# A two-layer trunk on eight cores: scores in one pass over 16 heads, or in two passes of eight with wide products between the key tiles

## Chip, cores and metric

One Trainium2 chip, all 8 NeuronCores, each with the same program on its own tokens. The metric is the device time of the slowest core in microseconds.

## The reference

512 tokens of width 2048 pass two residual layers, each behind an RMS norm. The layer that the change touches is stick-breaking attention with 16 heads of 128:

```
q, k, v, gate = split(xn @ w_in, 4)
z = q . k * scale                      per head, strictly earlier tokens only
between = reverse cumsum of log_sigmoid(-z), without the own term
a = exp(log_sigmoid(z) + between)
x = x + ((a @ v) * silu(gate)) @ w_out
```

The second layer is a short gated convolution, `(b * conv(c * u) * silu(gate)) @ w_out`. All is float32.

## The kernel before

Each core owns 64 tokens (four blocks of 16) and carries two halo tokens ahead of each block, 72 columns (`Q`) in all. It never forms k and v. For attention it multiplies the scaled queries of a head with the key weights ("absorbed keys", `absorb`, L1028 to L1040), and the result with x (`scores`, L1042). Behind the softmax-like weights it sums x with them (`weighted_x`, L1104) and multiplies the sum with the value weights (`output_tiles`, L1131). The contraction over the 2048 columns of x goes in 16 tiles (`KT`).

Two kinds of product occur. A **native** one takes a 128x128 tile of float32 weights as the stationary operand and 72 columns as the moving one; the trace shows two records for it. A **wide** one (`wide`, L953) takes 72 tokens as stationary and 512 columns of weights as moving, with both operands split in a high and a low part: three products a tile. The low part costs VectorE a subtraction (`w_low`, L301) and the high part ScalarE a cast (`w_high`, L394), each per half piece (`HALVES`, eight halves of two tiles to a group of 512 columns). Scores and `weighted_x` also work on high and low parts, three products each.

Weights come in pieces of 1 MB through SP's queue, in the order that `load_order` writes out, into a ring of 6 slots, later of 6 + 8 + 2. SP waits in that order for each slot's last reader (L352), so everything behind a waiting load waits too. The x tiles for the scores (256 KB each) stand in the same queue (L363) with three buffers, and four loads of 1 MB bring x token by token (L366); it is squared, scaled and split once on ScalarE and VectorE (L427, L432, L670) and kept for the values.

The order of TensorE's work is written out (L1166 to L1195): four groups of wide queries; 16 key tiles, each with three chunks of 6, 5 and 5 heads, absorbing one tile ahead of the scores; eight native gates, with the sums over later tokens (`later_sums`) between them; then the value tiles, with two groups of wide gates between the heads. Between scores and `later_sums` VectorE masks (`z_mask`, L676) and ScalarE takes abs, exp and ln (L437 to L445). ScalarE and VectorE have written-out orders of their own, and each engine works strictly in its order. Behind attention come the output projection (L1200), the second layer and its projection, untouched apart from slots.

## Time and profile before

| | us |
|---|---|
| median of 3 runs (lowest to highest) | 649.48 (649.37 to 649.98) |
| the profiled execution | 649.27 |
| its span, slowest core | 647.6 (644.2 to 647.6 over the cores) |
| TensorE busy | 623.1 (96%) |
| VectorE busy | 340.5 (53%) |
| ScalarE busy | 294.8 (46%) |
| DMA, mean over the span | 276 GB/s, 178.65 MB |

The span runs from the first to the last instruction on the slowest core; the time includes what lies around it. A matmul's end is modelled, and records of neighbours overlap, so lengths are read from start to start. PE is TensorE, PEld its weight loads, DVE VectorE, ACT ScalarE, SPq and ACTq the queues that issue DMAs.

### The profile page before, as it was taken

To read this page: it belongs to the slowest core of one execution; us is meant where nothing else is said; L and a number is where in the kernel's file an instruction comes from. 1 tells how busy PE (TensorE), PEld (TensorE's weight loads), DVE (VectorE), ACT (ScalarE), POOL (GpSimd) and SP (SyncE) were. 2 spreads that over 40 slices of the span, in tenths; PEclk is the share of its full clock that TensorE was granted. 3 is DMA by queue.
4 is the path that set the end of the run, shared out by engine and by line. 5 is a ranking of instruction groups with operands and counts; after the bars stand their busy time and mean duration, and the time that the engine had idled before them with its cause. 6 is when DMAs were issued, how large, how long until landed. Compare 5 with 4: busy or idle time off the path is not lost.

```text
span 647.6 us, 10132 instructions; the slowest of 8 cores (644.2 to 647.6 us)
## 1 busy us (share of the span) xinstructions
PE 623.1 (96%) x4366; PEld 552.6 (85%) x4366; DVE 340.5 (53%) x446; ACT 294.8 (46%) x354; POOL 1.2 (0%) x9
## 2 busy tenths in 40 slices
PE   6999999999999999999999999999999999999785
PEld 5655999999999999998999965689999999998553
DVE  4787433355464242222322379973664654554996
ACT  4664325545438242222222277753444444244574
POOL 0000000000000000000000000000000000000000
PEclk8899999999999999999999999999999999999699
DMA  8999999776329851789979599999999999999993
GB/s 251 327 336 335 315 309 320 191 176 215 132 72 306 278 190 42 231 249 275 306 243 300 183 309 336 340 333 335 337 325 333 334 341 348 320 329 345 332 343 113
DMA packets 30591, 178.65 MB, mean 276 GB/s; under 512 B 3212, under 2 KB 7436, under 8 KB 9996
## 3 DMA queue, kind: packets, MB, share of 16 engines
q1 hardware_dynamic: 30176, 177.29, 84.7%
q10 hardware_dynamic: 372, 0.73, 0.4%
q8 instruction: 34, 0.56, 0.4%
q14 instruction: 9, 0.07, 0.0%
HBM read 177.48 MB, written 0.52 MB: 275 GB/s over the span
## 4 chain that ended last, share of the span: by engine, by line
PE 69%; DMA 19%; DVE 6%; ACT 3%; SPq 1%; issue 1%; ACTq 0%; DVEq 0%
PE ps L963 14%; DMA late_ring<-w_wide 11%; PE ps L1057 10%; PE ps L1162 10%; PE ps L1119 9%; DMA ring<-w_wide 9%; PE ps L1038 8%; PE ps L1138 8%; PE ps L976 6%; DVE w_low L301 4%; PE ps L1085 2%; PE ps L1073 1%; ACT w_high L394 1%; SPq L358 1%; ACT softplus_sb L441 0%
## 5 line engine op out<-in xcount | busy, mean ns | idle before, releaser
L301 DVE TENSOR_TENSOR w_low<-ring,w_high 128x1024 fp32r<-128x1024 f32 x94 | 112.4, 1219 | 79.7 <-ACT w_high L394 79.6
L394 ACT CAST w_high<-ring 128x1024 fp32r<-128x1024 f32 x94 | 95.5, 1046 | 88.0 <-PE ps L963 42.9
L301 DVE TENSOR_TENSOR w_low<-late_ring,w_high 128x1024 fp32r<-128x1024 f32 x66 | 78.5, 1220 | 50.1 <-ACT w_high L394 50.0
L394 ACT CAST w_high<-late_ring 128x1024 fp32r<-128x1024 f32 x66 | 66.9, 1046 | 65.6 <-PE ps L976 32.8
L1057 PE MATMUL ps<-qp,x_halves 128*128 128x288 f32 (+2 forms) x528 | 78.3, 297 | 0.0
L1138 PEld LDWEIGHTS ps<-u,ring 128*128 128x128 f32 x512 | 68.6, 191 | 3.0
L1057 PEld LDWEIGHTS ps<-qp,x_halves 128*128 128x128 f32 x528 | 69.1, 190 | 0.1
L1138 PE MATMUL ps<-u,ring 128*128 128x72 f32 x512 | 66.9, 266 | 0.0
L1119 PE MATMUL ps<-a,x_split 128*128 128x180 f32 (+5 forms) x432 | 63.3, 303 | 0.0
L665 DVE SCALAR_TENSOR_TENSOR qp<-ps,prm,qp 128x360 fp32r<-128x360 f32 (+1 forms) x48 | 29.6, 618 | 63.8 <-ACT qp L421 63.8
L1038 PE MATMUL ps<-q_scaled,ring 128*128 128x72 f32 x512 | 62.8, 271 | 0.1
L1038 PEld LDWEIGHTS ps<-q_scaled,ring 128*128 128x128 f32 x512 | 61.8, 192 | 0.4 <-issue 0.2
L1119 PEld LDWEIGHTS ps<-a,x_split 128*128 128x128 f32 x432 | 60.9, 190 | 1.3 <-ACT u L472 0.3
L421 ACT ACTIVATE qp<-ps,prm 128x360 fp32r<-128x360 f32 (+1 forms) x48 | 27.9, 582 | 71.3 <-PE ps L1038 71.3
L1162 PEld LDWEIGHTS ps<-x_gained,late_ring 128*128 128x128 f32 x480 | 55.7, 192 | 1.2
L1162 PE MATMUL ps<-x_gained,late_ring 128*128 128x72 f32 x480 | 55.2, 274 | 0.0
L976 PE MATMUL ps<-w_high,x_split 128*128 128x512 f32 x128 | 53.3, 416 | 0.7 <-DVE w_low L301 0.7
L976 PE MATMUL ps<-w_low,x_split 128*128 128x512 f32 x128 | 50.3, 393 | 0.0
L1162 PEld LDWEIGHTS ps<-x_gained,ring 128*128 128x128 f32 x416 | 48.2, 192 | 0.9
L963 PE MATMUL ps<-w_high,xq_high 128*72 128x512 f32 x96 | 40.6, 423 | 7.8 <-DVE w_low L301 6.7
L1162 PE MATMUL ps<-x_gained,ring 128*128 128x72 f32 x416 | 47.9, 274 | 0.0
L963 PE MATMUL ps<-w_high,xq_low 128*72 128x512 f32 x96 | 40.0, 417 | 0.0
(131 smaller groups left out, 720.6 us busy)
## 6 DMA issues: line engine op xcount, KB each, us to landing
ring<-w_wide SPq DMA_DIRECT2D x47, 1024.0 KB, 15.7
late_ring<-w_wide SPq DMA_DIRECT2D x33, 1024.0 KB, 23.0
ring<-w_k SPq DMA_DIRECT2D x16, 1024.0 KB, 14.3
ring<-w_v SPq DMA_DIRECT2D x16, 1024.0 KB, 13.6
late_ring<-w_n SPq DMA_DIRECT2D x15, 1024.0 KB, 24.5
ring<-w_n SPq DMA_DIRECT2D x13, 1024.0 KB, 23.3
ring<-w_g SPq DMA_DIRECT2D x8, 1024.0 KB, 10.1
last_a<-w_wide SPq DMA_DIRECT2D x6, 1024.0 KB, 28.3
```

What stands on the lines that cost most here:

```text
L301: return engine.tensor_tensor(wl[:, n % SPLITS, :], raw_part(w, i), wh[:, n % SPLITS, :].bitcast(F32), ALU.subtract)
L394: nc.scalar.copy(wh[:, n % SPLITS, :], raw_part(w, i)).then_inc(w_hi, 1)
L421: nc.scalar.activation(qp[:, kt % 2, 0, columns], ps[:, BANKS_QP[unit % 2], 0:width], ACT.Copy, scale=prm[:, G_AT + kt:G_AT + kt + 1]).the ...
L665: nc.vector.scalar_tensor_tensor(qp[:, kt % 2, 1, columns], ps[:, BANKS_QP[unit % 2], 0:width], prm[:, G_AT + kt:G_AT + kt + 1], qp[:, kt ...
L963: last = nc.tensor.matmul(ps[0:Q, bank, :], (xs_low if product == 1 else xs_high)[:, kt, :], (wl if product == 2 else wh)[:, n % SPLITS, c ...
L976: last = nc.tensor.matmul(ps[0:2 * OWN, bank, :], xs[:, kt, :], part[:, n % SPLITS, WIDE * k:WIDE * (k + 1)], start=kt == 0 and part is wh ...
L1038: last = nc.tensor.matmul(ps[:, BANKS_QP[unit % 2], Q * (h - h0):Q * (h - h0 + 1)], slot(("k", kt, 0))[:, P * h:P * (h + 1)], q_s[:, h, :] ...
L1057: last = nc.tensor.matmul(by_head(z_bank(t, h0, h1, bank, c0), h1 - h0), x, q[:, h0:h1, Q - SEEN[t]:Q], start=kt == 0 and product == 0 and ...
L1085: last = nc.tensor.matmul(ps[:, BANKS_NG[j], Q * (i % GROUP):Q * (i % GROUP + 1)], weights[:, kt, :], xq[:, kt, :], start=kt == 0, stop=kt ...
L1119: nc.tensor.matmul(to, xl if product == 1 else xh, by_head(a_[:, int(product == 2), z_columns(t, h0, h1)], h1 - h0), start=t == TB - 2 and ...
L1138: last = nc.tensor.matmul(ps[:, BANK_O + c, Q * (h - h0):Q * (h - h0 + 1)], slot(("v", kt, 0))[:, P * h:P * (h + 1)], u[:, kt % 2, Q * h:Q ...
L1162: last = nc.tensor.matmul(ps[:, BANKS_NATIVE[stage % STAGES], Q * i:Q * (i + 1)], weights[:, kt, :], x1g[:, kt, :], start=kt == 0, stop=kt ...
```

## The change

It splits the 16 heads into two passes of eight (`PASSES`, `HALF`). The key loop has 32 steps, 16 a pass, each with two units of four heads; the key weights are laid out so that a piece of 1 MB serves two steps of a pass. Query groups 0 and 1 are made ahead of the loop. Query groups 2 and 3 and the gates 0 and 1 are made inside it, one wide product between every two native ones (`wide_part` in `absorb`), six a step. Three gate groups are wide and one is native; gate 2 lies between the heads of the first value tiles. Scores have five chunks a pass instead of eleven for all heads. The softplus of pass 0 is worked out during pass 1. The weights a take the tokens' scale, so x is no longer scaled.

x is no longer kept: each tile comes once per pass and once more for the values (`x_v`), from ScalarE's queue, with two buffers; 12 MB in place of 8. Squares of x are summed tile by tile (`xk_square`, `add_squares`) and over partitions at step 15 (`token_sums`). The ring has 13 slots, with three more behind attention, and slots are handed out in the order of release.

```diff
+PASSES = 2
+HALF = HEADS // PASSES
+UNITS = HALF // GROUP
+TILES = PASSES * KT
...
+ZH_AT = tuple(HALF * sum(SEEN[t + 1:]) for t in range(TB))
+ZH = HALF * sum(SEEN)
+Z_CHUNKS = ((0, 0, GROUP, 0, 0), (0, GROUP, HALF, 1, 0), (3, 0, HALF, 1, GROUP * SEEN[0]), (1, 0, HALF, 2, 0), (2, 0, HALF, 3, 0))
 Z_PRODUCTS = 3 * len(Z_CHUNKS)
+CHAINS = ((0, 0, ZH), (1, 0, ZH_AT[0]), (1, ZH_AT[0], ZH))
+ABS_DONE, EXP_DONE, LN_DONE = (1, 4, 6), (2, 5, 7), (3, 8, 9)
+A_TILES = (2, 1, 0, 3)
...
-SLOTS = 6
-LATE_SLOTS = HALVES
-LAST_SLOTS = 2
-LATE_KT = KT // LATE_SLOTS
+SLOTS = 13
+LAST_SLOTS = 3
 SPLITS = 4
 AHEAD = range(SPLITS)
 BEHIND = range(SPLITS, HALVES)
-WIDE_GATES = 2
+WIDE_GATES = 3
 NATIVE_GATES = GROUPS - WIDE_GATES
-X_RAW, X_SPLIT = 3, 3
+X_BUFFERS = 2
...
+BANKS_WIDE = (6, 7)
+BANK_SSQ = 0
+BANK_RSB0 = 1
+BANKS_QP = (4, 5)
+BANK_NG = 4
 BANK_U = 0
 BANK_O = 3
-BANK_G = 6
-BANK_GT = 7
+BANK_LAST_0 = 5
 BANK_LAST = 7
+BANK_SSQ_T = 6
...
+LEAD = 3
+Z_READ = TILES // 2 - 1
+SOFTPLUS_AT = Z_READ + 2
+GATE0_AT = Z_READ + 8
+GATE2_AT = 8
...
-    early = [what for w in range(W_Q, W_GATE) for what in wide(w)]
-    gates = [what for w in range(W_GATE, W_OUT0) for what in wide(w)]
-    for kt in range(KT):
-        early += [("k", kt, 0)] + (gates[0:2] if kt == KT - 3 else [])
-    early += [("g", i, 0) for i in range(GROUP * NATIVE_GATES)] + gates[2:4]
+    early = wide(W_Q) + wide(W_Q + 1)
+    for g in range(TILES // 2):
+        early += [("k", g, 0), ("wide", W_Q + 2 + g // PIECES, g % PIECES)]
+    gates = wide(W_GATE + 2)
+    early += [("g", 0, 0), ("g", 1, 0), gates[0], ("g", 2, 0), ("g", 3, 0)]
...
     for kt in range(KT):
...
-    return order + [(what, cycle[n % len(cycle)]) for n, what in enumerate(late)]
+        early.append(("v", kt, 0))
+        if kt % 2 == 0 and kt // 2 + 1 < len(gates):
+            early.append(gates[kt // 2 + 1])
+
+    order, released, free = [], 0, list(range(SLOTS))
+    for what in early + late:
+        if not free:
+            if order[released][0] == ("v", KT - 2, 0):
+                free += [SLOTS, SLOTS + 1]
+            free.append(order[released][1])
+            if order[released][0] == ("v", KT - 1, 0):
+                free.append(SLOTS + 2)
+            released += 1
+        order.append((what, free.pop(0)))
+    return order
...
+            def x_load(n):
+
+                wait(act, xk_lo, n - X_BUFFERS + 1)
+                wait(act, xk_squared, min(n - X_BUFFERS + 1, KT))
+                act.dma_start(xr[:, n % X_BUFFERS, :], x_k[n % KT] if n < TILES else x_v[n - TILES]).then_inc(xk_landed[n % X_BUFFERS], 16)
+
+            def xk_high(n):
+
+                act.wait_ge(xk_landed[n % X_BUFFERS], 16 * (n // X_BUFFERS + 1))
+                if n < TILES + X_BUFFERS:
+                    wait(act, scored, n - X_BUFFERS + 1)
+                else:
+                    act.wait_ge(u_done, n - X_BUFFERS - TILES + 1)
+                nc.scalar.copy(xs[:, n % X_BUFFERS, 0, :], xr[:, n % X_BUFFERS, :]).then_inc(xk_hi, 1)
+
+            def xk_square(n):
+
+                wait(act, sums_added, n - 1)
+                nc.scalar.activation((acc if n == 0 else sqk)[:, :], xr[:, n % X_BUFFERS, :], ACT.Square).then_inc(xk_squared, 1)
...
+            def a_high(t):
+
+                act.wait_ge(s_done, PASSES)
+                act.wait_ge(a_exp, 3 if t == 0 else 2)
+                nc.scalar.activation(a_tile(t, 0), zm_tile(t), ACT.Copy, scale=rs_t[:, t:t + 1]).then_inc(a_hi, 1)
...
             root(0, Q, 1)
...
+            for n in range(HALVES, HALVES * UNITS):
                 w_high(n)
+                if n in (HALVES * UNITS - 4, HALVES * UNITS - 2):
+                    x_load((n - HALVES * UNITS + 4) // 2)
+            w_high(HALVES * UNITS)
+            w_high(HALVES * UNITS + 1)
             qp_high(0, 0)
             xk_high(0)
+            xk_square(0)
             qp_high(0, 1)
...
+            x_load(2)
+            w_high(HALVES * UNITS + 2)
+            for n in range(TILES):
+                xk_high(n + 1)
+                if n + 1 < KT:
+                    xk_square(n + 1)
+                if n + 1 < TILES:
+                    qp_high(n + 1, 0)
+                x_load(n + 3)
+                w_high(HALVES * UNITS + LEAD + n)
+                if n + 1 < TILES:
+                    qp_high(n + 1, 1)
+                if n == Z_READ:
                     root(1, P, TB)
...
+                if n == SOFTPLUS_AT:
+                    softplus_abs(0)
+                if n == SOFTPLUS_AT + 1:
+                    softplus_exp(0)
+                if n == SOFTPLUS_AT + 2:
+                    softplus_ln(0)
+                if n == SOFTPLUS_AT + 4:
+                    softplus_high(0)
+                if n == GATE0_AT:
+                    gate_silu(0)
             softplus_abs(1)
             softplus_exp(1)
...
+            softplus_abs(2)
+            softplus_exp(2)
             softplus_ln(1)
...
+            softplus_ln(2)
             softplus_high(1)
+            softplus_high(2)
+            w_high(HALVES * UNITS + LEAD + TILES)
             weights_exp(0)
...
             weights_exp(1)
...
+            a_high(A_TILES[0])
+            weights_exp(2)
+            for t in A_TILES[1:]:
+                a_high(t)
+            xk_high(TILES + 1)
+            x_load(TILES + 3)
+            gate_silu(1)
             native_silu(0)
...
             for kt in range(KT):
 
...
+                if kt < HALVES - SPLITS or kt >= KT - SPLITS:
+                    w_high(HALVES * (W_GATE + 2) + SPLITS + kt - (KT - HALVES if kt >= KT - SPLITS else 0))
+                if kt == GATE2_AT:
+                    gate_silu(2)
                 u_scale(kt, 0)
                 u_scale(kt, 2)
...
+                if kt + 2 < KT:
+                    xk_high(TILES + kt + 2)
+                if kt + 4 < KT:
+                    x_load(TILES + kt + 4)
+                if kt == KT - 4:
+                    act.wait_ge(gate_t, WIDE_GATES)
                     act.dma_start(x1[0:Q, :], x_own).then_inc(own_landed, 16)
...
+            for i in range(HALVES):
+                w_low(HALVES + i)
+                if i == 2:
+                    q_scale(0)
+                if i == 3:
+                    copy_scales(0, BANK_RSB0)
+                if i == 4:
+                    q_copy(0)
+            w_low(HALVES * UNITS)
+            q_scale(1)
+            w_low(HALVES * UNITS + 1)
             qp_low(0, 0)
+            q_copy(1)
             xk_low(0)
             qp_low(0, 1)
...
+            w_low(HALVES * UNITS + 2)
+            for n in range(TILES):
+                if n == Z_READ:
+                    q_copy(3)
+                xk_low(n + 1)
+                if n + 1 < KT:
+                    add_squares(n + 1)
+                if n == Z_READ:
+                    dve.wait_ge(ssq_done, 1)
+                    inverse_rms(1, ps[:, BANK_SSQ_T, 0:TB], rs_t[:, :])
+                if n + 1 < TILES:
+                    qp_low(n + 1, 0)
+                w_low(HALVES * UNITS + LEAD + n)
+                if n == Z_READ:
+                    dve.wait_ge(mask_landed, 16)
+                    dve.wait_ge(scored, KT)
+                    for chunk in Z_CHUNKS:
+                        z_mask(0, *chunk)
+                if n + 1 < TILES:
+                    qp_low(n + 1, 1)
+                if n == HALVES - 1:
+                    q_scale(2)
+                if n == HALVES + 1:
+                    q_copy(2)
+                if n == Z_READ - 1:
+                    q_scale(3)
+                if n == SOFTPLUS_AT + 3:
+                    softplus_sum(0)
+                if n == SOFTPLUS_AT + 5:
+                    softplus_low(0)
+                if n == GATE0_AT + 2:
+                    gate_copy(0)
+            dve.wait_ge(scored, TILES)
+            for chunk in Z_CHUNKS[2:] + Z_CHUNKS[0:2]:
+                z_mask(1, *chunk)
+            softplus_sum(1)
+            softplus_sum(2)
+            subtract_first()
+            softplus_low(1)
+            softplus_low(2)
+            w_low(HALVES * UNITS + LEAD + TILES)
+            dve.wait_ge(s_done, 2)
+            subtract_sums(1, 2)
+            subtract_sums(1, 1)
+            subtract_sums(1, 3).then_inc(d_done, 1)
+            subtract_sums(1, 0).then_inc(d_done, 1)
+            for n, t in enumerate(A_TILES):
+                a_low(n, t)
...
+            def wide_part(n, m0=0, m1=3 * PART_KT):
+
+                w, i = divmod(n, HALVES)
+                if i == 0 and m0 == 0:
+                    if w < W_GATE + UNITS:
+                        pe.wait_ge(q_ready, w - 1)
+                    else:
+                        pe.wait_ge(gate_copied, 1)
+                    if w == W_GATE:
+                        pe.wait_ge(rs_steps, RS_STEPS + 1)
+                wide(w, i, BANKS_WIDE[w % 2], xqh, xql, m0, m1)
+
+            def absorb(n, c):
+
+                pass_, kt = divmod(n, KT)
+                if c == 0 and kt % 2 == 0:
+                    wait_landed(pe, ("k", n // 2, 0))
+                if kt == 0:
+                    pe.wait_ge(q_ready, UNITS * pass_ + c + 1)
+                wait(pe, qp_lo, UNITS * (n - 1) + c + 1)
+                for i in range(GROUP):
+                    h = HALF * pass_ + GROUP * c + i
+                    m = P * (HALF * (kt % 2) + GROUP * c + i)
+                    last = nc.tensor.matmul(ps[:, BANKS_QP[c], Q * i:Q * (i + 1)], slot(("k", n // 2, 0))[:, m:m + P], q_s(h), start=True, stop=True)
+                    if i == GROUP - 1:
+                        last.then_inc(qp_ready, 1)
+                    else:
+                        wide_part(HALVES * UNITS + n, 3 * c + i, 3 * c + i + 1)
...
+            def token_sums():
+
+                pe.wait_ge(q_ready, 3)
+                pe.wait_ge(sums_added, KT - 1)
+                for t in range(TB):
+                    last = nc.tensor.matmul(ps[:, BANK_SSQ_T, t:t + 1], acc[:, P * t:P * (t + 1)], ones[:, 0:1].bitcast(F32), start=True, stop=True)
+                last.then_inc(ssq_done, 1)
...
+            queries(0)
+            queries(1)
             absorb(0, 0)
...
+            queries_transposed(1)
             absorb(0, 1)
...
+            for n in range(TILES):
+                if n == HALVES:
+                    queries_transposed(2)
+                if n == Z_READ:
+                    token_sums()
+                    queries_transposed(3)
+                if n == GATE0_AT + 1:
+                    gates_transposed(0)
+                if n == Z_READ:
+                    absorb(n + 1, 0)
+                    scores(n, 0)
+                    scores(n, 1)
+                    absorb(n + 1, 1)
+                    absorb(n + 2, 0)
+                    absorb(n + 2, 1)
+                elif n == Z_READ + 1 or n == TILES - 1:
+                    scores(n, 0)
+                    scores(n, 1)
+                else:
+                    for c in range(UNITS):
+                        absorb(n + 1, c)
+                        scores(n, c)
+            native_gate(0)
             later_sums(0)
...
+            native_gate(1)
+            native_gate(2)
             later_sums(1)
...
+            native_gate(3)
+            wide_part(HALVES * (W_GATE + 2))
+            wide_part(HALVES * (W_GATE + 2) + 1)
             weighted_x(0)
...
+            gates_transposed(1)
             for kt in range(1, KT):
                 weighted_x(kt)
                 output_tiles(kt - 1)
...
+                if kt == GATE2_AT + 1:
+                    gates_transposed(2)
```

## Rows read from the trace of the kernel before

**Rows 1.** The page: busy time of the engines, and GB/s in 40 slices of 16.2 us.
```profile
PE 623.1 (96%) x4366; PEld 552.6 (85%) x4366; DVE 340.5 (53%) x446; ACT 294.8 (46%) x354; POOL 1.2 (0%) x9
...
GB/s 251 327 336 335 315 309 320 191 176 215 132 72 306 278 190 42 231 249 275 306 243 300 183 309 336 340 333 335 337 325 333 334 341 348 320 329 345 332 343 113
```

**Rows 2.** The chain of waits in order of time: start us, us, what.
```profile
520.55 32.24 DMA late_ring<-w_wide
```

**Rows 3.** Windows: length, busy us (instructions) of each engine, granted clock, DMA share, GB/s.
```profile
65.30:190.40 125.10, 124.96 (x1045) 124.71 (x1044) 54.51 (x80) 55.14 (x81) 0.00 (x0) 1.00 0.72 213
...
372.00:423.00 51.00, 50.28 (x228) 31.30 (x227) 45.76 (x52) 40.24 (x49) 0.00 (x0) 1.00 1.00 328
```

**Rows 4.** PE timeline at the stage borders: start us, us, engine, line, operation, out<-in.
```profile
190.41 17.98 PE L1085 MATMUL ps<-xq,ring 128*128 128x72 f32 x160
...
229.03 3.95 PE L1119 MATMUL ps<-a,x_split 128*128 128x216 f32 x27
...
371.82 0.43 PE L963 MATMUL ps<-w_high,y_high 128*72 128x512 f32 x1
```

**Rows 5.** The chain of waits within one key tile of the loop.
```profile
93.02 1.29 PE ps L1038 x12
94.31 1.51 PE ps L1057 x11
...
96.89 1.30 PE ps L1057 x11
...
99.26 1.53 PE ps L1057 x11
```

**Rows 6.** PE timeline: first of the six wide products that end at 229.03.
```profile
227.60 0.43 PE L963 MATMUL ps<-w_high,xq_high 128*72 128x512 f32 x1
```

**Rows 7.** PE timeline: value tiles with and without wide products between the heads.
```profile
355.64 0.78 PE L1138 MATMUL ps<-u,ring 128*128 128x72 f32 x6
...
359.69 0.56 PE L1138 MATMUL ps<-u,ring 128*128 128x72 f32 x4
...
360.32 3.96 PE L1119 MATMUL ps<-a,x_split 128*128 128x216 f32 x27
...
364.51 3.69 PE L1138 MATMUL ps<-u,ring 128*128 128x72 f32 x32
368.03 0.42 PE L983 MATMUL ps<-ident,gate 72*128 72x72 f32 x4
```

**Rows 8.** PE timeline: transposes of query group 1.
```profile
45.17 0.41 PE L983 MATMUL ps<-ident,q_tok 72*128 72x72 f32 x4
```

**Rows 9.** ACT timeline: high parts, among them the first of the tenth piece.
```profile
39.89 1.05 ACT L394 CAST w_high<-ring 128x1024 fp32r<-128x1024 f32 x1 [0.38 <-PE ps L963]
```

**Rows 10.** The page's costliest groups: count, busy us, mean ns, idle before.
```profile
L301 DVE TENSOR_TENSOR w_low<-ring,w_high 128x1024 fp32r<-128x1024 f32 x94 | 112.4, 1219 | 79.7 <-ACT w_high L394 79.6
...
L665 DVE SCALAR_TENSOR_TENSOR qp<-ps,prm,qp 128x360 fp32r<-128x360 f32 (+1 forms) x48 | 29.6, 618 | 63.8 <-ACT qp L421 63.8
...
L421 ACT ACTIVATE qp<-ps,prm 128x360 fp32r<-128x360 f32 (+1 forms) x48 | 27.9, 582 | 71.3 <-PE ps L1038 71.3
```

**Rows 11.** DVE timeline: first and last of the six rms steps, and the eleven z_mask.
```profile
131.49 0.16 DVE L615 TENSOR_SCALAR small<-small 128x4 f32<-128x4 f32 x1
...
132.73 0.16 DVE L625 TENSOR_TENSOR small<-small 128x4 f32<-128x4 f32 x1
...
190.88 4.46 DVE L676 SCALAR_TENSOR_TENSOR z_masked<-ps,small,mask_sb 128x216 f32<-128x216 f32 x11
```

**Rows 12.** ACT timeline: a table load.
```profile
208.21 1.28 ACT L454 ACT_TABLE_LOAD   x1
```

**Rows 13.** DMA issues on ScalarE's queue: count, KB each, median us from issue to landing.
```profile
mask_sb<-mask ACTq DMA_DIRECT2D x1, 90.0 KB, 9.9
prm<-params ACTq DMA_DIRECT2D x1, 48.0 KB, 2.8
```

550 lines of the change are left out of this document (210 added, 340 removed).

## The prediction

> **What bounds the kernel now.** I read the page first. TensorE is busy for 96% of the span, so little waiting is to be had, and the DMA rate falls far below its level only between the eighth and the 23rd slice [rows 1]. The chain of waits then says what sets the end: behind 520 us a single 32 us stretch of it is a transfer of weights [rows 2]. The windows agree: from 372 us on the DMA engines are full, at 328 GB/s, while over the key loop they have a share of 0.72 [rows 3]. So the kernel has two parts. Up to the end of attention (371.8 us, first product of the output projection) [rows 4] TensorE sets the pace. Behind it the weights do.
>
> That second part starts with a full ring. Both load orders let 14 late pieces go out by the last value tile: with 13 slots the FIFO of the new order reaches them at the same events (v13, the last u_done, v14). What remains, 82 pieces of 1 MB, takes the same time from there. Hence each microsecond by which attention ends later or earlier is passed on whole: end = end of attention + 275.8 us in this execution (647.6 - 371.8), and 1.7 us lie around the span (649.27). The sum below is made against this execution, which stands 0.2 us under the median of 649.48.
>
> **Stages before.** Key loop to 190.4, then native gates and sums to 229.0, values to 371.8 [rows 4]. One key tile costs 3.4 us of absorbing (16 heads, e.g. 1.29 for six) and 1.51 + 1.30 + 1.53 = 4.34 us of scores; the loop's 125.1 us over 16 tiles is 7.8 each [rows 3, 5].
>
> **The price of a wide product.** Alone, six wide products take 1.4 us, 0.23 each [rows 4, 6]. Between native ones: a value tile's 16 heads with six wide products run from 355.64 to 360.32, 4.68 us; without them from 364.51 to 368.03, 3.52 us. So one costs 1.16 / 6 = 0.19 us. Two heads and one wide product (359.69 to 360.32) take 0.63, less 2 x 0.22 again 0.19 [rows 7]. The new pattern has one head between two wide products. The trace has none such. Its bounds: 0.23 (nothing hidden), and 0.12 if one of the head's two weight loads (0.22 / 2 = 0.11) vanished wholly under the wide product. I take 0.19, from the two-head row, the nearest.
>
> **Part by part, TensorE up to the end of attention.**
>
> 1. Start. The first two query groups end at 41.0: the transposes of group 1 stand at 45.17 behind three halves of 1.4 us of group 2 [rows 8]. Before, groups 2 and 3 follow, at the DMA's pace. Now the key loop begins. Its first wide product needs the tenth piece; before, ScalarE cast from that piece at 39.9 [rows 9]. Two x tiles (0.5 MB) now come in between, so about 40.5; the high part takes 1.05 and the low part 1.22 [rows 10], so 42.8, 1.6 us of idle. On VectorE q_scale, w_low, qp_low and q_copy(1) then stand in a row ahead of absorb(0,1), another 1.7. Start: 3.3 us idle.
>
> 2. Loop. Per step n: 8 heads x 0.22 = 1.75, six wide 6 x 0.19 = 1.14, together 2.89; scores 15 instead of 16.5 products for half the heads at the same columns: 9 of 288 columns at 0.137 (1.51 / 11) [rows 5], 3 of 432 at 0.19 (somewhat less than in proportion), 3 of 144 at 0.11 (a weight load, half a head), 2.13 us. 32 steps x 5.02 = 160.6. ScalarE has casts, squares, two qp and a wide half, 3.7 us a step, VectorE 3.6: both are hidden, if their order holds. One late qp_low at the first step: 0.7.
>
> 3. What the passes add on TensorE's own queue: token sums 0.9 and three sets of transposes 1.3. The transposes of queries 2 and 3 wait for qp and q_scale queued ahead on VectorE: 0.8. At n = 15 the first wide product waits for the first step of the rms chain, behind q_copy(3) and xk_low: 1.2.
>
> 4. Change of pass. TensorE ends scores(15) and absorb(16,1), 1.44 us, and wants absorb(17,0), whose bank needs qp_low(16,0). On VectorE that stands behind the rms chain, which waits for ScalarE's root, which stands behind qp_high(16,1): 1.44 + 0.58 [rows 10], root 0.2, the chain's other steps 1.2 (before, 131.49 to 132.89) [rows 11], qp_low 0.5, so ready 3.85 us after scores(15), idle 2.4. Then absorb(17,1) needs qp_low(16,1), which stands behind w_low(34) (1.22) and five z_mask (11 took 4.46, so 2.3 to 2.5) [rows 11]: ready at 8.1, idle 2.8. Together 5.2 us. The next scores read no earlier bank, so nothing is queued twice.
>
> 5. Gate 0 at n = 23: a table load of 1.28 [rows 12] and the silu of some 0.6 stand behind qp_high(24,1) while only 1.07 us of scores cover them: 1.4 idle. The softplus of pass 0 (1440 columns, three functions with two table loads) fits into the 1.3 us that ScalarE has free per step; without that cover it would cost 7.
>
> Key loop ends at 41.0 + 3.3 + 160.6 + 0.7 + 2.2 + 2.0 + 5.2 + 1.4 = 216.4 (before 190.4).
>
> 6. Gap. Before 38.6 us. Four native gates of 3.6 (17.98 / 5) [rows 4] go, -14.4; one more wide half comes, +1.4; the sums have 56 products for 66 and the 0.8 us wait goes: 23.9. The softplus of pass 1 (864 and 576 columns) must be done after gate 0, the first sums and two more gates, 14.2 us; my chain gives 14.0, so it is covered with nothing to spare. The remaining exp and splits end 2 us ahead of their use.
>
> 7. Values. Before 142.8. Eight tiles lose their wide products (8 x 1.16) and gate_half(1) goes (1.4): 132.2. New on ScalarE ahead of u_scale(0): x_load(35), a table load, gate_silu(1), native_silu, w_high(52). weighted_x(1) waits for it: 2.3. Total 134.5. The x tiles have two tiles of time, 15 us, to land.
>
> Sum: 216.4 + 23.9 + 134.5 = 374.8, 3.0 us later than 371.8. Time: 649.3 + 3.0 = **652.3 us**.
>
> **The x loads.** They leave SP's queue, where they stood behind waits for slots, for ScalarE's (0.4 us of issue each, in the 3.7). Buffers fall from three to two: x_load(n+3) goes out only after xk_high(n+1), its square, qp_high and xk_low, 1.8 us behind the landing of tile n+1. Two steps therefore last at least L + 1.8 us, L the time to land; above L = 8.2 the loop is held up. And SP's ring of 13 keeps the engines full meanwhile: a step takes 1.3 MB, 260 GB/s, of some 333, so filling ten slots takes most of the loop. Bounds: 2.8 us for a small load on ScalarE's queue with idle engines; 9.9 for the mask, 90 KB on the same queue beside SP's weights [rows 13]. Sharing turn by turn with one 1 MB piece (3.15 us at 333 GB/s) gives 2.8 + 3.15, about 6. The middle of 6 and 9.9 is 8.0, just under 8.2: no cost in the sum, the upper end is a rival. The Trainium skill (DMA: Bandwidth & Descriptors, Queues, rings and completion order) says that each engine takes turns between the queues that have work, packet by packet; by it, x waits a turn and the sum stays 652.3; the mask row speaks for longer turns.
>
> **Rivals.**
>
> A, x starves the loop (0.26). With L = 9.9 a step is (9.9 + 1.8) / 2 = 5.85, +0.83 over 16 steps of the first pass, until the ring is full: +13.3, 665.6 us. For it: the mask. Against it: that one sample falls into the start-up, when the rate was still rising.
>
> B, faster: between single heads a wide product hides more than between two or three (0.17). At 0.12 each, 192 x 0.07 = 13.4 us come off: 638.9 us; it decides from 0.168 down (4.3 us over 192). Against it: rows 7 give 0.04 us of gain per wide product with two heads between as over the whole tile. The Trainium skill (TensorE: Matmul & The Clock Gate, The mechanism) says that TensorE pulls weight loads ahead of running matmuls where they hit the background buffer; taken for both loads of a head it gives B; the rows show a gain of 0.04 of the 0.22.
>
> C, unforeseen queue order in the new loop, slower by 8 and more (0.05). The change surely does what it says: loads and banks follow from the code.
>
> **How the numbers follow.** The likeliest case has 0.52, own range 647 to 657 (idle terms of 11 us good to 40%). What a measurement can tell from no change is about 0.2%, 1.3 us. Of the 0.52, 0.06 are faster and 0.08 the same. Faster 0.17 + 0.06 = 0.23, same 0.08, slower 0.69. The range goes from 643 (leaving out the far half of B) to 668.
>
> **What would show it.** Right: key loop steps of 5.0 us, L963 between single heads at 0.19, some 5 us of idle ahead of absorb(17, 0) and (17, 1), output projection starting near 375 and the DMA full behind it. Rival A: ScalarE's L413-like casts waiting on DMA, steps near 5.9. Rival B: steps near 4.6. Wrong altogether: a first output product under 370 with steps of 5.0, or a tail that is not 275.8.

## The result, and the profile after

The changed kernel takes 677.7 us (median of 4 runs, 672.9 to 683.8), the kernel before 649.4. The ratio is 1.0413, 95% interval [1.0387, 1.044]: slower, and far outside the range of the prediction. Ratios here leave out slow runs (one half of the cores over 1% longer than the other, or the run over 1.5% above the fastest of its kernel), so a ratio can differ from the quotient of two medians. In each run all eight cores have a span; the time is that of the slowest. I read core 1, which nothing unusual delayed (667.3 us; before 644.2), and the slowest, core 0.

The cores' spans and granted clocks:
```profile
core 0: 682.0 us, clock 0.947
core 1: 667.3 us, clock 0.969
```

The PE timeline of core 1 at the borders of stages and in one step (start us, us, engine, line, operation, out<-in, records, and in brackets the idle time before and who ended it). L1118 is a native head of `absorb`, L1031 a wide product, L1152 `scores`:
```profile
44.41 0.43 PE L1031 MATMUL ps<-w_high,xq_high 128*72 128x512 f32 x1 [2.82 <-DVE w_low L305]
47.78 0.70 PE L1118 MATMUL ps<-q_scaled,ring 128*128 128x72 f32 x2 [1.03 <-DVE q_scaled L696]
...
51.41 0.54 PE L1118 MATMUL ps<-q_scaled,ring 128*128 128x72 f32 x2
...
52.66 1.24 PE L1152 MATMUL ps<-qp,x_halves 128*128 128x288 f32 x7
...
53.74 0.34 PE L1118 MATMUL ps<-q_scaled,ring 128*128 128x72 f32 x2
53.88 0.43 PE L1031 MATMUL ps<-w_high,xq_high 128*72 128x512 f32 x1
54.15 0.34 PE L1118 MATMUL ps<-q_scaled,ring 128*128 128x72 f32 x2
...
63.27 0.44 PE L1118 MATMUL ps<-q_scaled,ring 128*128 128x72 f32 x2 [1.79 <-DVE qp L712]
65.70 2.14 PE L1152 MATMUL ps<-qp,x_halves 128*128 128x288 f32 x7 [0.76 <-DVE qp L712]
98.70 0.47 PE L1051 MATMUL ps<-ident,tokens_major 72*128 72x72 f32 x4 [1.95 <-DVE tokens_major L692]
138.72 0.42 PE L1031 MATMUL ps<-w_high,xq_high 128*72 128x512 f32 x1 [1.04 <-DVE q_scaled L696]
145.95 0.44 PE L1118 MATMUL ps<-q_scaled,ring 128*128 128x72 f32 x2 [2.25 <-DVE qp L712]
149.63 0.70 PE L1118 MATMUL ps<-q_scaled,ring 128*128 128x72 f32 x2 [2.02 <-DVE qp L712]
193.94 0.47 PE L1051 MATMUL ps<-ident,tokens_major 72*128 72x72 f32 x4 [1.56 <-ACT tokens_major L500]
237.54 0.53 PE L1171 MATMUL ps<-softplus_split,later 128*128 128x288 f32 x2 [0.39 <-DVE z_masked L719]
258.49 1.32 PE L1206 MATMUL ps<-a,x_halves 128*128 128x216 f32 x10
394.35 0.43 PE L1031 MATMUL ps<-w_high,y_high 128*72 128x512 f32 x1
```
The same border on core 1 of the kernel before:
```profile
371.13 0.43 PE L963 MATMUL ps<-w_high,y_high 128*72 128x512 f32 x1
```
These answer to [rows 4, 7, 8]. One head and one wide product take 54.15 - 53.74 = 0.41 us; undisturbed, a step (107.01 to 112.05 us between first scores) takes 5.04. The output projection starts at 394.35 and the span ends at 667.3: a tail of 272.9 us. Core 1 of before has 371.13 and a span of 644.2, a tail of 273.1. So the tail is passed on whole, and 23.2 us more lie ahead of it. The key loop ends at 233.4, where 216.4 was forecast.

The idle spells from 41 to 233 us add up to 16.7 us; 12.6 were forecast. The larger part of the loss is in another column. The windows of core 1 (length, busy us (instructions) of PE, PEld, DVE, ACT, POOL, then granted clock, DMA share, GB/s):
```profile
41.00:66.00 25.00, 18.59 (x114) 16.68 (x113) 13.10 (x19) 11.80 (x19) 0.00 (x0) 0.86 1.01 338
...
101.00:107.00 6.00, 6.00 (x39) 5.69 (x39) 2.75 (x4) 3.13 (x5) 0.00 (x0) 0.81 1.02 321
107.00:140.00 33.00, 31.75 (x238) 29.73 (x236) 22.23 (x35) 18.02 (x30) 0.00 (x0) 1.00 0.92 295
140.00:153.00 13.00, 8.73 (x53) 7.86 (x52) 7.29 (x16) 4.54 (x8) 0.00 (x0) 0.79 0.32 110
...
196.00:203.00 7.00, 7.00 (x44) 6.63 (x44) 2.96 (x4) 3.12 (x6) 0.00 (x0) 0.80 0.43 128
203.00:230.00 27.00, 27.00 (x201) 25.37 (x200) 16.52 (x23) 14.16 (x21) 0.00 (x0) 1.00 0.80 267
```
Before, the whole loop had a clock of 1.00 [rows 3]. Now the clock falls to half behind the longer idle spells, though not behind each (the 1.04 us at 138.72 leave it at 1.00): in the timeline above, the native record of 0.34 us is one of 0.54 at 51.41, and the seven scores products at 65.70 take 2.14 for 1.24. TensorE may then be busy for 100% of a window (101 to 107) and still lose 19% of it. Over the ten windows from 41 to 230 us, of which six are shown, length times (1 - clock) adds up to 11.9 us; in 1.5 us of this TensorE was idle anyway, so 10.4 us are lost while it works.

Where the idle at 63 and 65 us comes from, the x tiles' own view says (core 1, 60 to 100 us):
```profile
  DMA x_raw<-x_k: 15.3, 8
...
DMA to landing us min/median/max: 8.8/9.6/9.9
```
ScalarE waits for x eight times, and an x tile lands 9.6 us after its issue, above the 8.2 up to which the forecast had it free of cost.

### The profile page after: what moved, and what is told of

Its sections match the earlier page's. It is cut to its first block, busy times and chain, and to the rows that moved or that the text cites. A ratio compares the mean times of both kernels' runs of the same rounds, so it can differ in the third digit from the quotient of the medians.

```text
span 682.0 us, 10190 instructions; the slowest of 8 cores (666.2 to 682.0 us)
## 1 busy us (share of the span) xinstructions
PE 641.1 (94%) x4240; PEld 569.3 (83%) x4240; DVE 374.7 (55%) x519; ACT 322.9 (47%) x424; POOL 1.2 (0%) x9
## 4 chain that ended last, share of the span: by engine, by line
PE 67%; DMA 15%; DVE 10%; ACT 4%; issue 2%; SPq 1%; ACTq 0%; DVEq 0%
PE ps L1252 17%; PE ps L1031 11%; PE ps L1044 10%; DMA x_raw<-x_k 8%; PE ps L1206 8%; PE ps L1228 8%; DVE w_low L305 6%; DMA ring<-w_wide 5%; PE ps L1152 4%; PE ps L1118 3%; PE ps L1184 3%; PE ps L1171 2%; DMA x_raw<-x_v 1%; ACT w_high L413 1%; DVE x_halves L700 1%
## 5 line engine op out<-in xcount | busy, mean ns | idle before, releaser
L305 DVE TENSOR_TENSOR w_low<-ring,w_high 128x1024 fp32r<-128x1024 f32 x164 | 196.5, 1221 | 102.6 <-ACT w_high L413 102.5
L413 ACT CAST w_high<-ring 128x1024 fp32r<-128x1024 f32 x164 | 167.3, 1047 | 114.7 <-PE ps L1044 61.4
L1118 PEld LDWEIGHTS ps<-q_scaled,ring 128*128 128x128 f32 x512 | 97.6, 202 | 16.5 <-DVE qp L712 5.6
L1118 PE MATMUL ps<-q_scaled,ring 128*128 128x72 f32 x512 | 92.0, 263 | 6.2 <-DVE qp L712 4.9
L1252 PEld LDWEIGHTS ps<-x_gained,ring 128*128 128x128 f32 x768 | 89.1, 192 | 1.7
L1252 PE MATMUL ps<-x_gained,ring 128*128 128x72 f32 x768 | 88.3, 274 | 0.0
L1152 PE MATMUL ps<-qp,x_halves 128*128 128x288 f32 (+2 forms) x480 | 84.6, 319 | 3.4 <-DVE qp L712 3.2
L1152 PEld LDWEIGHTS ps<-qp,x_halves 128*128 128x128 f32 x480 | 71.3, 195 | 5.3 <-issue 4.3
L1206 PE MATMUL ps<-a,x_halves 128*128 128x180 f32 (+5 forms) x432 | 64.0, 305 | 0.9 <-ACT u L494 0.9
L1206 PEld LDWEIGHTS ps<-a,x_halves 128*128 128x128 f32 x432 | 60.3, 190 | 1.8 <-ACT u L494 1.1
L1031 PE MATMUL ps<-w_high,xq_high 128*72 128x512 f32 x112 | 50.2, 448 | 9.8 <-DVE w_low L305 8.4
L700 DVE TENSOR_TENSOR x_halves<-x_raw,x_halves 128x512 fp32r<-128x512 f32 x48 | 33.2, 691 | 36.2 <-ACT x_halves L441 36.2
L453 ACT ACTIVATE qp<-ps,prm 128x288 fp32r<-128x288 f32 x64 | 31.9, 499 | 43.9 <-PE ps L1118 43.5
L1044 PE MATMUL ps<-w_low,x_split 128*128 128x512 f32 x128 | 50.3, 393 | 0.0
L1031 PE MATMUL ps<-w_low,xq_high 128*72 128x512 f32 x112 | 49.8, 445 | 0.0
L1031 PE MATMUL ps<-w_high,xq_low 128*72 128x512 f32 x112 | 49.7, 444 | 0.0
```

What stands on the lines that cost most here:

```text
L305: return engine.tensor_tensor(wl[:, n % SPLITS, :], raw_part(w, i), wh[:, n % SPLITS, :].bitcast(F32), ALU.subtract)
L413: nc.scalar.copy(wh[:, n % SPLITS, :], raw_part(w, i)).then_inc(w_hi, 1)
L453: nc.scalar.activation(qp[:, n % 2, 0, GQ * c:GQ * (c + 1)], ps[:, BANKS_QP[c], 0:GQ], ACT.Copy, scale=prm[:, G_AT + n % KT:G_AT + n % KT ...
L700: nc.vector.tensor_tensor(xs[:, n % X_BUFFERS, 1, :], xr[:, n % X_BUFFERS, :], xs[:, n % X_BUFFERS, 0, :].bitcast(F32), ALU.subtract).then ...
L1031: last = nc.tensor.matmul(ps[0:Q, bank, :], (xs_low if product == 1 else xs_high)[:, kt, :], (wl if product == 2 else wh)[:, n % SPLITS, c ...
L1044: last = nc.tensor.matmul(ps[0:2 * OWN, bank, :], xs[:, kt, :], part[:, n % SPLITS, WIDE * k:WIDE * (k + 1)], start=kt == 0 and part is wh ...
```

## The experiments

Single variants are compared with a repeat of the changed kernel. A **stage mark** makes it independent of the tail: the start of the first product of the sums (L1171 at 237.54 above), as the median of the eight cores. The repeat has 234.7 us; it ran beside the kernel before at 645.4 us, the first four variants at 645.8. A **high core** is one that stands some 10 us or more over the median core of its run.

**The reference.** No edit.

> The changed kernel once more, as the reference for single variants on this chip. All theories: a ratio between 1.03 and 1.04 to the kernel before; stages of an undisturbed core as in its first profile, with some 16 us of idle TensorE between 41 and 233 us and stretches at half the granted clock behind them.

Ratio 1.0365 [1.0345, 1.0386], median of four runs 674.9 us. Seven cores at 662.3 to 666.2 us, core 4 at 678.8. As expected; the one high core is taken up below.

**A third raw x buffer.**
```diff
-                act.dma_start(xr[:, n % X_BUFFERS, :], ...
+                act.dma_start(x_raw(n), ...
...
-                x_load(n + 3)
+                if n + 4 < KT + 2:
+                    x_load(n + 4)
...
```
Up to tile 17 `x_raw(n)` is buffer n % 3; the third stands where `sq` was.

> A third raw x buffer for tiles up to 17, in a place that is free in the loop; each of these loads goes out one tile earlier. Theory M (the loop loses 17 us more than forecast in two about equal ways: idle spells, and half the granted clock behind each): the idle ahead of the step of tiles 2, 3 and 5 (1.79 + 0.76 + 0.43 us) goes, with the half clock behind it (65.7 to 69.1 us, 1.7 us lost); all other idle spells stay. Time 4 to 6 us under the changed kernel, the ratio to the kernel before about 1.034. Rival X (late x tiles are nearly the whole loss): 12 us or more, ratio 1.023 or less. Rival P (the order at the change of pass is the loss): no change, 1.041.

Ratio 1.0285 [1.0237, 1.0333]; stage mark 229.6, 5.1 us earlier. The idle of tiles 2, 3 and 5 is gone and steps there are 5.0 us. Late x is a cause, for 5 us of 17; rival X is out.

**The root early.** One line of ScalarE's queue moves.
```diff
+                if n == Z_READ:
+                    root(1, P, TB)
                 if n + 1 < TILES:
                     qp_high(n + 1, 0)
...
-                if n == Z_READ:
-                    root(1, P, TB)
```


> ScalarE takes the square root of the rms chain ahead of qp_high(16,0) instead of behind w_high(34) and qp_high(16,1). VectorE no longer stands 5.75 us in the chain, so qp_low(16,0) is ready by the time TensorE wants absorb(17,0), z_mask runs right behind scores(15), and qp_low(16,1) is ready at the end of absorb(17,0). Theory M: the two idle spells of 2.25 and 2.02 us go, and the half clock behind them (records of 0.54 for 0.34 us from 149.6 to 155.4 us, some 2 us lost): 6 to 7 us under the changed kernel, ratio about 1.031. If waits alone count: 4.3 us, 1.035. Rival X: no change, as the x loads stay late, or even a new wait on x behind it.

Stage mark 227.9, 6.8 us earlier; median core 658.3 for 664.8. Only one of its runs was free of a high core, 661.9 us, so there is no interval. Its core 5, ahead of absorb(17,0) and behind:
```profile
137.87 2.34 PE L1152 MATMUL ps<-qp,x_halves 128*128 128x288 f32 x15
143.52 0.44 PE L1118 MATMUL ps<-q_scaled,ring 128*128 128x72 f32 x2 [0.43 <-DVE qp L712]
144.98 2.33 PE L1152 MATMUL ps<-qp,x_halves 128*128 128x288 f32 x15
```
From scores(15) to scores(16) it is 7.1 us, where core 1 of the changed kernel took 12.4. The 4.3 us of idle fell to 0.4; the other 1.5 us are the clock.

**TensorE kept busy in its waits.** Each wait stays; products that nobody reads fill it.
```diff
+            def fill(bank, products):
+                for i in range(products):
+                    nc.tensor.matmul(ps[:, bank, 0:P], ident[:, :], ident[:, :], start=True, stop=True)
...
+                if n == KT + 1 and c == 0:
+                    pe.wait_ge(q_ready, GROUPS)
+                    fill(BANKS_WIDE[1], 10)
```


> All waits stay where they are; TensorE computes products that nobody reads (128x128 times 128x128 into a PSUM bank that is free just then, 0.21 us each at the full clock) while it waits: 12 + 4 at the start of the key loop, 8 ahead of absorb(3,0), 9 ahead of the transposes of queries 2, 4 in absorb(16,0), 10 and 9 ahead of absorb(17,0) and absorb(17,1), 7 ahead of the transposes of gate 0. Theory M: the granted clock stays near 1.00 from 41 to 230 us, and the time falls by what half the clock costs, 8 to 10 us (ratio about 1.027), with the waits as before. If the half clock in the records costs nothing that counts (rivals X and P: waits alone): no change or up to 2 us more, 1.041 to 1.045.

Ratio 1.0263 [1.0244, 1.0281], 6.6 us under the reference; stage mark 229.5, 5.2 us earlier. Core 1's windows:
```profile
41.00:66.00 25.00, 24.30 (x186) 22.64 (x185) 16.27 (x23) 13.26 (x22) 0.00 (x0) 1.00 1.02 343
...
140.00:153.00 13.00, 13.00 (x100) 12.15 (x98) 8.52 (x16) 6.42 (x9) 0.00 (x0) 1.00 0.55 202
```
The clock is 1.00 where it was 0.86 and 0.79, and work of no use made the kernel faster. That shows the clock as a cost of its own, of 5 to 7 us: less than the 8 to 10 expected, as some fills took longer than their wait (16 records of 1.99 us at 57.67, where x was no longer late). That TensorE's activity releases the lower clock is also what the Trainium skill says (TensorE: Matmul & The Clock Gate, Part 1: The HAM clock gate); these windows agree. They don't show that busy time alone is enough: below, a core is busy for all of a window of 30 us at a clock of 0.50.

**The wide products as a block.**
```diff
                     if i == GROUP - 1:
                         last.then_inc(qp_ready, 1)
-                    else:
-                        wide_part(HALVES * UNITS + n, 3 * c + i, 3 * c + i + 1)
+                wide_part(HALVES * UNITS + n, 3 * c, 3 * c + 3)
```


> In absorb(n,c) the three wide products stand behind the four native ones in place of between them. If a wide product between single native ones costs 0.19 us and alone 0.23: 6 x 0.04 more in each of 32 steps, steps of 5.28 in place of 5.04, 7.7 us over the changed kernel, ratio about 1.053. If the alternation hides nothing, no change; if it hides more than the forecast took (rival B), 14 us or more, ratio from 1.063. As qp becomes ready at the same place or earlier, waits don't grow.

A miss in sign: ratio 1.0341 [1.032, 1.0363], stage mark 232.3, 2.4 us earlier than the alternation. The term was near: undisturbed steps are 5.22 us for 5.02, so the alternation hides (5.22 - 5.02) / 6 = 0.03 us per wide product, for 0.04. But with natives in a row, qp is ready some 0.6 us earlier for each unit. That carried over to ScalarE's queue: the first x_load of the loop left at 47.8 us for 50.3 (core 5), the waits for x at tiles 2 and 5 went, and most of those beside the softplus of pass 0. Here the dearer products cost less than the waits that the cheaper ones brought.

**The transposes a tile later.**
```diff
-                if n == HALVES:
+                if n == HALVES + 1:
                     queries_transposed(2)
...
-                if n == GATE0_AT + 1:
+                if n == GATE0_AT + 2:
                     gates_transposed(0)
```
VectorE's copies of them move a tile later too.

> The transposes of queries 2 and of gate 0 stand one key tile later on TensorE, and their copies one tile later on VectorE. Theory M: the waits of 1.95 us (for q_scale) and 1.56 us (for gate 0's silu) vanish, as VectorE and ScalarE have a whole step for their part, and with them the half clock behind them (0.81 over 6 us and 0.80 over 7): 5 to 6 us under the changed kernel. If waits alone count: 3.5 us. If the wait only moves to the next one in the queue (the step before x lands): 1 us or less.

Ratio 1.0314 [1.0295, 1.0334], 3.3 us under the reference; stage mark 230.1, 4.6 earlier. Both waits are gone. The gain stands between "waits alone" by the ratio and "waits and clock" by the mark.

**All four.** The fourth edit loads the first piece of wide weights for queries 2 ahead of the first native key tile, by reversing one pair of the load order; it was not run alone.

> Four edits together: the root early, the third raw x buffer, the transposes later, and the tenth piece of wide weights loaded ahead of the first native key tile. Theory M: what the changed kernel has over the forecast's 5.02 us steps is idle and the half clock behind it, so both go nearly whole: key loop to 41.3 + 2 (start) + 160.6 + 2.2 (sums, transposes) + 1.0 (wait at tile 15) + 1.6 (three steps with softplus) + 0.5 = 209 us in place of 233, the span 24 us shorter, ratio 0.995 to 1.003. A rival: steps cannot stay at 5.02 once they are not held up, as ScalarE, VectorE or the DMA engines become the next bound: loop end at 216 or later, ratio 1.01 or more. If the clock falls for another reason than idle (power: it falls in dense stretches), the granted clock stays under 0.96 and the ratio is 1.01.

Stage mark 216.2, 18.5 us earlier, steps at 5.02 to 5.04 with a clock of 1.00 in the loop. Less than expected: the loop of core 1 ends at 211.7 us, where 209 was computed (some 213 by this mark), and the median core has 646.0 us, 18.8 less than the repeat's and not 24. The ratio is 1.0079 [1.0059, 1.0099], though it leaves out the two of four runs in which one core or two stood at 659.

**The same with blocks.**

> The same four edits, with the wide products behind the four native ones. In the changed kernel the block form won 5 us or so although its steps are longer (5.22 for 5.02 us), because qp is ready earlier and the x loads go out earlier. Theory M: with the waits removed otherwise, that cover is worth nothing any more, and the block form loses what alternation hides: 32 x 0.20 = 6.4 us less 1.6 of the softplus steps, so 4 to 5 us slower than the four edits alone. If the alternation was worth nothing in itself: equal within 1 us.

Ratio 1.0095 [1.0078, 1.0112], stage mark 218.7, 2.5 us later than with the alternation. So with its waits gone the alternation wins by the mark, by less than the 4 to 5 expected; the two ratios can't be told apart.

**The high cores.** In the four edits' profile core 2 has 659.6 us and core 1 645.6. Core 2's PE timeline:
```profile
217.18 0.53 PE L1190 MATMUL ps<-softplus_split,later 128*128 128x288 f32 x2 [2.02 <-DVE z_masked L738]
...
222.41 13.86 PE L1203 MATMUL ps<-xq,ring 128*128 128x72 f32 x64
```
and its windows, with core 1's below:
```profile
220.00:250.00 30.00, 30.00 (x137) 29.69 (x137) 11.60 (x17) 13.88 (x17) 0.00 (x0) 0.50 0.32 116
...
220.00:250.00 30.00, 26.98 (x196) 25.44 (x195) 17.30 (x25) 18.29 (x23) 0.00 (x0) 0.94 0.48 164
```
Core 1 idles 0.39 us ahead of the sums, and the same 64 native products are:
```profile
219.30 7.30 PE L1203 MATMUL ps<-xq,ring 128*128 128x72 f32 x64
```
On core 2 the tile x_v(0) landed late: ScalarE's cast waited 2.3 us for it, VectorE's low part and z_mask stood behind, and TensorE idled 2.02 us. The clock then was at half, with TensorE busy throughout, from 219 to 253 us, when the wide products had begun (249 us). The slowest core of the changed kernel has the same:
```profile
239.87 0.53 PE L1171 MATMUL ps<-softplus_split,later 128*128 128x288 f32 x2 [1.55 <-DVE z_masked L719]
...
245.80 13.86 PE L1184 MATMUL ps<-xq,ring 128*128 128x72 f32 x64
```
Of the 80 cores in the ten profiles of kernels with this order, ten idle 1.18 us or more ahead of the first sums, and all ten have a lowered clock behind it; of the 70 with 1.11 us or less none has. On each of the ten ScalarE's cast had waited 1.48 us or more for x_v(0). On seven of them the clock stays at half for 27 to 38 us, and these are all the high cores profiled; on three it comes back after 3 to 7 us, and their spans are 662.2 to 664.2 us. Two runs put this to the test: take the tile out of the way, and add a delay.

**The end of the loop reordered.**
```diff
             softplus_exp(2)
+            xk_high(TILES)
+            w_high(HALVES * UNITS + LEAD + TILES - 1)
+            x_load(TILES + 2)
```
These leave the last turn of the loop; xk_low(TILES) and its w_low go behind z_mask on VectorE.

> The changed kernel with the end of the key loop reordered alone (tile 32's cast, its low part and the wide half behind z_mask and the first exponentials). Theory M: loop, pass change and start as in the changed kernel; undisturbed cores 0.4 us faster or equal; but no core stands 12 us or more over the others, since the slowest core of the changed kernel is one where x_v lands late, VectorE comes to z_mask 1 us later, TensorE idles 1.25 us or more ahead of the first sums and then runs at half the clock until the values. Ratio 1.030 to 1.034 with a small spread. Rival (single slow cores are chance of the chip): again one core or two in most runs some 13 us over the rest.

Stage mark 233.9. Ratio 1.0364 [1.0345, 1.0382], the reference's own and above the 1.030 to 1.034 expected, but the median of four runs is 669.3 us for 674.9. TensorE idles ahead of the first sums on no core. Three runs have all cores within 6 us; one run has two cores of one pair at 678 us, against the expectation, and there is no profile of it. The kernel before, beside it, has one run of 13 with such a pair (673.2 and 672.5 us, the others 642 to 646), so a pair like this needs no late x_v.

**The delay alone.** On the changed kernel, ahead of z_mask of pass 1:
```diff
+            for i in range(2):
+                wait(dve, held, i)
+                nc.vector.tensor_tensor(by_head(tok[:, :]), ...).then_inc(held, 1)
```


> The changed kernel itself with two more VectorE operations of 0.6 us each in a row ahead of z_mask of the second pass, and nothing else. On the kernel with six edits the same delay fell ahead of the second sums (1.89 us of idle) and set only some cores back, by 7 us. Here it falls ahead of the first sums: 0.39 + 1.3 us of idle or more on every core. Of 80 cores profiled so far the ten with 1.18 us or more there had the half clock behind it, none of the others. Theory M: nearly all eight cores then stand 10 to 14 us over the undisturbed cores of the changed kernel (677 to 679 for 664), ratio about 1.055. Rival (idle costs just itself): 665.5 on most cores, ratio 1.038 in undisturbed runs.

Ratio 1.0574 [1.0558, 1.0589]. All eight cores idle 1.84 us or more, and all have a lowered clock behind it, for 6.8 us on four cores and 24 to 38 us on the other four; the spans go from 667.6 us up:
```profile
core 0: 681.6 us, clock 0.947
core 1: 672.2 us, clock 0.963
core 2: 667.6 us, clock 0.971
```
The windows of cores 0 and 2 behind the first sums:
```profile
238.00:268.00 30.00, 30.00 (x136) 29.88 (x137) 8.20 (x14) 13.19 (x15) 0.00 (x0) 0.50 0.46 139
...
238.00:268.00 30.00, 27.27 (x193) 25.80 (x193) 15.70 (x23) 19.08 (x24) 0.00 (x0) 0.90 0.44 167
```
This ran on another chip, where the kernel before has 648.4 us for 645.4, so I compare within the core. From the first sums to the output projection undisturbed cores of the changed kernel take 156.8 to 158.3 us; here it is 159.6 (core 2) to 170.7 (core 0). With the added idle, about 1.3 us of VectorE work cost between 3 and 15 us a core. So it is shown that an idle spell ahead of the first sums can make a high core, and one stands ahead of every high core that was profiled. How long the clock then stays low differs: half of the eight stayed under the 10 to 14 us expected.

**All six edits.** The four, the end reordered, and gate 1's silu between two exponentials, native_silu at tile 8 of the values.
```diff
             weights_exp(0)
+            gate_silu(1)
             weights_exp(1)
```


> The four edits of the run with all of them, and two more. At the end of the key loop the cast of tile 32, its low part and the wide half leave the place ahead of z_mask and softplus for one behind the first exponentials; and gate 1's silu goes between two exponentials of the weights, native_silu to tile 8 of the values. Theory M: the idle ahead of the first sums is 0.4 us or less on every core, whatever x_v does, so no core has the half clock from 219 to 252 us (13 us in the cores of earlier runs that show it); and the 2.6 us of idle ahead of weighted_x(1) go, with the half clock of the same place: undisturbed cores 4 us under those of the four edits (641.5 for 645.5), all eight within 3 us of each other, ratio 0.995 to 0.999. Rival: late x_v tiles stop TensorE somewhere else then, at the first values, and single cores stay 10 us over the rest, ratio 1.005 or more.

Ratio 1.0014 [0.9999, 1.0028]: no difference from the kernel before can be told, where 0.995 to 0.999 was expected. Stage mark 214.8, end of attention on core 1 at 369.05 us, its tail again 272.9; no core over 645.0 in the profile. So edits that only take waits away, and with them the low clock, gave back the whole of the loss. The median core of the profile has 642.5 us, 3.5 under the four edits' and near the 4 expected, but the slowest still stands 2.5 us over it.

**The delay on that kernel.**

> The kernel with all six edits, and two more VectorE operations of 0.6 us each in a row ahead of z_mask of the second pass, so that on every core TensorE idles some 1.7 us ahead of the first sums. Theory M: every core then runs at half the granted clock through the native gates and sums to the wide halves ahead of the values, 11 to 14 us more than without the two operations, a multiple of the 1.3 us of work that were added. Rival (idle costs just itself): 1 to 1.5 us more.

Ratio 1.0138 [1.0122, 1.0154], 8 us more for 1.2 us of work, where 11 to 14 were expected. The delay fell elsewhere than I meant: ahead of the second sums, 1.89 us of idle on every core. The windows of cores 1 and 5 behind it:
```profile
227.00:245.00 18.00, 17.17 (x71) 15.51 (x72) 8.42 (x13) 11.27 (x13) 0.00 (x0) 0.53 0.44 154
...
227.00:245.00 18.00, 15.20 (x113) 13.88 (x113) 12.00 (x17) 14.30 (x17) 0.00 (x0) 1.00 0.70 237
```
Five cores had half the clock for 17 us and spans of 651.3 to 652.5 us, two for 6.8 us (647.8 and 645.6), core 5 not at all (644.9). The same idle can cost 7 us more or nothing more.

**A smaller ring.** `SLOTS = 9` for 13.

> The changed kernel with a ring of 9 slots instead of 13. If x tiles land late because the DMA engines are kept full by SP's filling of the ring: SP soon waits for slots, the DMA share between 60 and 100 us falls from 1.00 to 0.85 or less, x tiles land in 6 us or less instead of 9.5, and the idle ahead of the steps of tiles 2, 3 and 5 goes, as with the third raw buffer (key loop 4 to 6 us shorter). The tail gets longer by four pieces of 3.15 us, 12.6 us, since it starts with a ring of 9. If a small load on ScalarE's queue takes 9 us whatever SP does: landing and loop stay as they are. Time: the changed kernel's plus 7, ratio about 1.05.

Core 1's windows:
```profile
60.00:100.00 40.00, 37.44 (x273) 34.61 (x272) 27.04 (x40) 23.33 (x38) 0.00 (x0) 1.00 0.84 283
100.00:136.00 36.00, 34.96 (x261) 32.88 (x260) 23.26 (x35) 20.91 (x33) 0.00 (x0) 1.00 0.84 277
```
and the landing of x from 100 to 136 us:
```profile
DMA to landing us min/median/max: 2.8/3.9/7.1
```
With the smaller ring x lands in 7.5 us at the median between 60 and 100 us, at a DMA share of 0.84 (core 1 of the changed kernel: 9.6 at 0.99), and in 3.9 us between 100 and 136, again at 0.84 (8.2 at 0.94). So what SP's queue keeps in flight does lengthen the landing, though the mean share alone doesn't say by how much, and 6 us or less is reached only in the second stretch. The stage mark is 232.0, 2.7 us earlier, less than 4 to 6. The tail is 280.2 us on core 1, 7.3 more, not 12.6. Ratio 1.0459 [1.0434, 1.0483], from two runs.

**Two more.** On all six: the first step of the rms chain ahead of q_copy(3), and tile 32 behind all of the softplus.

> The kernel with all six edits, and two more. At tile 15 VectorE takes the first step of the rms chain ahead of q_copy(3) and xk_low(16), since TensorE's next wide product waits for that step; tile 32's cast, low part and the wide half go behind all of the second pass's softplus instead of between its functions. Theory M: the wait of 1.04 us at tile 15 shrinks to 0.2 or less, the 0.86 us ahead of the second sums to 0.3: 1.2 to 1.5 us under the six edits (1.0014), ratio 0.999 to 1.000. Rival: the queues only pass the wait on (q_copy(3) late for absorb(16,1), the wide half late for SP's slot): no change, 1.001.

Ratio 1.0012 [1.0002, 1.0021] on another chip. The waits of 1.04 and 0.86 us went, and the idle came back at the first values (1.85 us for 0.91 ahead of weighted_x(1)). The rival held; no version beats the kernel before.

## Why the prediction was wrong

*Right.* The tail: each microsecond is passed on (272.9 and 273.1 us on core 1; over the eight cores tails are 272.7 to 275.0 us, before 273.1 to 275.8, and the 275.8 of the forecast was the longest of them). The price of a wide product between single heads, 0.19 (0.41 less a head's 0.22); rival B is out. The undisturbed step, 5.04 us for 5.02. The waits at the change of pass, in place and cause, 4.3 us for 5.2; at tile 15, 1.04 for 1.2; at gate 0, 1.56 for 1.4; the start, 3.85 for 3.3, though there by luck: its two parts measured 2.82 for 1.6 and 1.03 for 1.7. The gap (25.1 for 23.9) and the values (135.9 for 134.5), with the wait of 2.60 us for ScalarE ahead of weighted_x(1).

*Wrong.* The time missed by 25.4 us: 20.2 ahead of the tail on core 1, and 5.2 because the time now stands 10.4 us over the span of core 1, where it stood 5.2. Three steps failed.

1. The sum priced an idle spell at its own length. Part 3 to 5 add 5.2, 1.2 and 1.4 us and take the rest of the loop at the clock of rows 3, which was 1.00 in a loop that hardly waited (0.14 us in 125.1). Most of the spells are followed by records at half the clock. This is the largest term: of the 17.0 us that the loop took over its forecast, 10.4 are clock lost while TensorE was busy and 4.1 more idle than forecast (16.7 for 12.6; the prediction's own count of "11 us" left some out). Filling the same waits gave back 6.6. No rival named it.
2. The x loads. "The middle of 6 and 9.9 is 8.0, just under 8.2: no cost in the sum." The measured 9.6 us lies at the upper bound. Rival A had the mechanism; its size was off, 5.85 us a step in all of the pass. In fact there were single waits of TensorE of 0.4 to 1.8 us at tiles 2, 3 and 5; undone, it gives 5 us. The ring of 9 shows the reason: the queue that keeps the engines full. My estimate of one turn beside one piece, 6 us, was too short by 3.6. By the Trainium skill (DMA: Bandwidth & Descriptors, Queues, rings and completion order) an engine takes its turns packet by packet; no run here shows the order of the packets.
3. The transposes. "The transposes of queries 2 and 3 wait for qp and q_scale queued ahead on VectorE: 0.8." Those of queries 2 alone waited 1.95, and taking this wait and the one for gate 0 away moved the mark by 4.6 us.

Beside these: "the x tiles have two tiles of time" was written of the values, but x_v(0) is cast at the end of the key loop, ahead of z_mask in both queues. There a late tile costs TensorE 1.2 us and more, and the clock behind it up to 14 on that core (659.6 for 645.6 us). As the time is that of the slowest of eight, a thing that happens to one core in eight counts in most runs. The rival of an unforeseen queue order had 0.05; this is of its kind.

What stays open: what made the pair of cores at 678 us in the reordered kernel, and why one and the same idle of 1.89 us lowers the clock for 17 us on five cores, for 6.8 on two and not at all on another.

## What to carry to other kernels

Where a loop has run TensorE without a pause, new waits can cost more than they last: read the granted clock beside the idle column. In this loop 3.8 us less idle at the change of pass were worth 6.8 us, and 3.5 us at the transposes 3.3 to 4.6; ahead of the first sums 1.3 us cost 3 to 15. Order each queue by who waits for the result: here five edits of order and one buffer, without one operation saved, were worth 23 us. With eight cores a late transfer must not stand ahead of work on the path, even if it is late on one core only.

## What the runs showed of the hardware

The clock was at half for 34 us (219 to 253 us, core 2 of the four edits) with TensorE busy for all of it, in native products of 72 columns and sums, and rose behind the start of the wide products. But with the delay alone it rose on four cores after 6.8 us, in the midst of the same narrow products, and on two after 24. In the loop with its wide products it rose after 3 to 7 us.

An idle of 1.11 us or less ahead of the first sums never lowered it in 70 cores, one of 1.18 or more always did, in ten cores and eight more. This holds for that place: an idle of 1.46 us didn't lower it at 35.55 us on core 1 of the kernel before, nor at 52.65 us on core 1 of the four edits.

The same 0.25 MB load on ScalarE's queue took 9.6 us at a DMA share of 0.99, and at 0.84 once 7.5 and once 3.9 (ring of 9), medians on core 1.
